# Early buffers for the first FFN weight slabs of a hybrid decoder layer, half a row tile normalised on ScalarE, and two other PSUM banks

## The edit

- The first four FFN slabs are loaded into buffers of their own (`eraw`, `ehi`, `elo`, 48 KB for each partition at the end of the region that `act` fills later). The loads stand between the last eight loads of the out projection; the high and low parts are made behind those of the slabs 28 to 31 of the out projection. The ring goes on with the slabs of the second pair of tiles.
- ScalarE normalises columns 1024 to 2047 of row tile 1, with a shift that VectorE works out in one instruction more; VectorE normalises the other half.
- In the loop over `k` ScalarE makes the high part of `hT` first and its scaling of `k + 2` behind it; neither engine splits a slab within this loop any more, and VectorE makes the four low parts of the second pair's slabs after it, ahead of the first tile sums.
- The second pair of tiles is accumulated in banks 4 and 5.

```diff
@@ -50,7 +50,8 @@
 GLU_PER = 4
 OUT0 = GLU0 + GLU_PER * 8
 OUT_PER = 8
-FFN0 = OUT0 + OUT_PER * 4
+EARLY = 4
+FFN0 = OUT0 + OUT_PER * 4 - EARLY
 FFN_PER, FFN_TURNS = 8, FT // 2
 DOWN0 = FFN0 + FFN_PER * FFN_TURNS
 DOWN_PER = 22
@@ -192,6 +193,11 @@
         qr = at("qr", o, [P, 2, TOK]); o += 2048
         assert o <= a3 + FT * 2 * TOK * 4 and a3 + FT * 2 * TOK * 4 + 4 * PAIRS <= nc.sbuf_usable_end
 
+        early = a3 + FT * TOK * 8 - 3 * EARLY * SLAB * 4
+        eraw = at("eraw", early, [P, EARLY, SLAB])
+        ehi = at("ehi", early + EARLY * SLAB * 4, [P, EARLY, SLAB], F32R)
+        elo = at("elo", early + 2 * EARLY * SLAB * 4, [P, EARLY, SLAB], F32R)
+
         bpar = at("bpar", a1, [P, 2, PAIRS, GROUP])
         bprod = at("bprod", a1 + 4096, [P, 4, PAIRS * GROUP])
         posi = at("posi", a2, [P, TOK], I32)
@@ -211,6 +217,9 @@
 
         raw_ready = [sem(f"raw_ready{s}") for s in range(RING)]
         hi_ready, lo_dve, lo_pool, slab_used = sem("hi_ready"), sem("lo_dve"), sem("lo_pool"), sem("slab_used")
+        early_ready = [sem(f"early_ready{n}") for n in range(EARLY)]
+        early_hi, early_lo, early_used = sem("early_hi"), sem("early_lo"), sem("early_used")
+        h_shift, normed_act = sem("h_shift"), sem("normed_act")
         half_done, row_free = sem("half_done"), sem("row_free")
         tile_free = [sem(f"tile_free{b}") for b in range(2)]
         rope_read, glu_a_read = sem("rope_read"), sem("glu_a_read")
@@ -377,11 +386,15 @@
                     load(i * 4 + (D_GLU0 + 16) + k, k, *late(i * 4 + (GLU0 + 16) + k))
                 sy.dma_start(gb[:, :, bass.ds(i * 512, 512)],
                              ln_rows[0:1, :, bass.ds(i * 512, 512)].to_broadcast([P, 2, 512])).then_inc(in_gb, 16)
-            with sy.Fori(0, 8) as i:
+            with sy.Fori(0, 6) as i:
                 for k in range(4):
                     load(i * 4 + D_OUT0 + k, k, *late(i * 4 + OUT0 + k))
-            for k in range(RING):
-                load(D_FFN0 + (0, 2, 1, 3)[k], k, *late(FFN0 + k))
+            for n in range(8):
+                load(D_OUT0 + 24 + n, n % RING, *late(OUT0 + 24 + n))
+                if n < EARLY:
+                    sy.wait_ge(row_free, 2 + 2)
+                    sy.dma_start(eraw[:, n:n + 1, :], slabs[D_FFN0 + n:D_FFN0 + n + 1].rearrange("a p n -> p a n")
+                                 ).then_inc(early_ready[n], 16)
             for k in range(RING):
                 load(D_FFN0 + RING + k, k, *late(FFN0 + RING + k))
             with sy.Fori(1, FFN_TURNS) as i:
@@ -738,12 +751,18 @@
                     high(i, OUT0, OUT_PER, k + RING)
             for k in range(RING):
                 high(3, OUT0, OUT_PER, k + RING)
+                ac.wait_ge(early_ready[k], 16)
+                nc.scalar.activation(ehi[:, k, :], eraw[:, k, :], ACT.Copy).then_inc(early_hi, 1)
 
             first_root()
             norm_root(0, 1)
             for k in range(RING, OUT_PER):
                 high(3, OUT0, OUT_PER, k + RING)
             norm_root(1, 2)
+            ac.wait_ge(h_shift, 1)
+            for c in (2, 3):
+                r_ = rows[:, 1, c * 512:(c + 1) * 512]
+                nc.scalar.activation(r_, r_, ACT.Identity, bias=sm[:, 1:2], scale=rstd[:, 1:2]).then_inc(normed_act, 1)
             def scale(k):
 
                 ac.wait_ge(h_psum, k // 2 + 1)
@@ -755,24 +774,24 @@
 
             for k in range(KT):
                 if k % 4 < 2:
-                    scale(k + 2)
                     ac.wait_ge(h_dve, k // 4 * 2 + k % 2 + 1)
                 else:
                     ac.wait_ge(h_act, k // 4 * 2 + k % 2 + 1)
                 nc.scalar.activation(hT[:, k, 0, :], tmp[:, k % 4, :], ACT.Copy).then_inc(h_hi, 1)
-                if k in (11, 13):
-                    high(0, FFN0, FFN_PER, RING + (k - 11) // 2)
+                if k % 4 < 2:
+                    scale(k + 2)
 
             def ffn_turn(i, first):
                 for e in range(2):
-                    if not (first and e == 0):
-                        high(i, FFN0, FFN_PER, 4 * e + RING)
-                        high(i, FFN0, FFN_PER, 4 * e + 1 + RING)
+                    def highs(k):
+                        if not (first and e == 0):
+                            high(i, FFN0, FFN_PER, 4 * e + k + RING)
+                            high(i, FFN0, FFN_PER, 4 * e + k + 1 + RING)
+                    highs(0)
 
                     ac.wait_ge(row_free, i * 4 + 11 + 2 * e)
                     nc.scalar.activation(tmp[:, 1, :], tmp[:, 0, :], ACT.Silu).then_inc(ffn_silu, 1)
-                    high(i, FFN0, FFN_PER, 4 * e + 2 + RING)
-                    high(i, FFN0, FFN_PER, 4 * e + 3 + RING)
+                    highs(2)
                     ac.wait_ge(ffn_prod, i * 2 + e + 1)
                     nc.scalar.activation(act[:, bass.ds(i * 2 + e, 1), 0, :], tmp[:, 3:4, :], ACT.Copy).then_inc(act_hi, 1)
             ffn_turn(0, True)
@@ -821,7 +840,7 @@
                              stop=(last and n == len(kts) - 1))
                 return ins
 
-            def feature_tile(bank, s, b, src, kts, first, last):
+            def feature_tile(bank, s, b, src, kts, first, last, whi=whi, wlo=wlo):
 
                 for n, kt in enumerate(kts):
                     hi = whi[:, s, (b + n) * P:(b + n + 1) * P]
@@ -1101,11 +1120,15 @@
             for t in range(2):
                 for k in range(6):
 
-                    pe.wait_ge(normed, 4 * t + k // 2 + 1)
+                    if t == 1 and k >= 4:
+                        pe.wait_ge(normed_act, 1)
+                    else:
+                        pe.wait_ge(normed, 4 * t + k // 2 + 1)
                     turn_h(k, t)
             for k in (6, 7):
 
                 pe.wait_ge((h_dve, h_act)[k - 6], 2)
+                pe.wait_ge(normed_act, 2)
                 for t in range(2):
                     turn_h(k, t)
 
@@ -1115,23 +1138,23 @@
                 if k == 0:
                     for e in range(2):
                         row_bank(8 + e)
+                    pe.wait_ge(early_lo, EARLY)
                 pe.wait_ge(h_lo, k + 1)
                 for e in range(2):
-                    if n == 0:
-                        late_low(FFN0 + 2 * h + e)
-                    ins = feature_tile(e, 2 * h + e, n, hT, (k,), k == 0, k == KT - 1)
-                    if n == 7:
-                        ins.then_inc(slab_used, 1)
-
-            def ffn_tiles(i, e0):
+                    ins = feature_tile(e, 2 * e + h, n, hT, (k,), k == 0, k == KT - 1, ehi, elo)
+                    if k == KT - 1:
+                        ins.then_inc(early_used, 1)
+
+            def ffn_tiles(i, e0, bank=0):
                 for e in range(e0, 4):
-                    row_bank(i * 4 + (8 + e))
+                    if not bank:
+                        row_bank(i * 4 + (8 + e))
                     for h in range(2):
                         k = 2 * e + h
                         late_low(i * FFN_PER + (FFN0 + k))
-                        feature_tile(e % 2, k % RING, 0, hT, range(8 * h, 8 * h + 8), h == 0, h == 1
+                        feature_tile(bank + e % 2, k % RING, 0, hT, range(8 * h, 8 * h + 8), h == 0, h == 1
                                      ).then_inc(slab_used, 1)
-            ffn_tiles(0, 2)
+            ffn_tiles(0, 2, 4)
             with pe.Fori(1, FFN_TURNS) as i:
                 ffn_tiles(i, 0)
 
@@ -1616,10 +1639,15 @@
             st.leave(3, DVE_OUT_STEPS)
             for k in range(RING):
                 out_low(3, k)
+                ve.wait_ge(early_hi, k + 1)
+                V.tensor_tensor(elo[:, k, :], eraw[:, k, :], ehi[:, k, :].bitcast(F32), ALU.subtract).then_inc(early_lo, 1)
 
             def normalise_rows(t):
 
-                for c in range(4):
+                if t == 1:
+                    V.scalar_tensor_tensor(sm[:, 1:2], moments[:, 1, 0:1], -1.0, rstd[:, 1:2], ALU.mult, ALU.mult
+                                           ).then_inc(h_shift, 1)
+                for c in range(4 if t == 0 else 2):
                     r_ = rows[:, t, c * 512:(c + 1) * 512]
                     V.tensor_scalar(r_, r_, moments[:, t, 0:1], rstd[:, t:t + 1], ALU.subtract, ALU.mult
                                     ).then_inc(normed, 1)
@@ -1628,7 +1656,6 @@
                 statistics(t)
                 inverse_root(t, 1 + t)
                 normalise_rows(t)
-                late_low(FFN0 + t, t)
 
             def scale(k):
 
@@ -1649,16 +1676,19 @@
                 h_low(k)
                 if k % 4 < 2 and k + 4 < KT:
                     scale(k + 4)
-                if k in (3, 6):
-                    late_low(FFN0 + 1 + k // 3, 1 + k // 3)
-            for k in range(2):
-                late_low(FFN0 + RING + k, k)
+            for k in range(RING):
+                late_low(FFN0 + EARLY + k, k)
 
 
             def ffn_turn(i, first):
                 def tile_sum(out_, bank, v):
 
-                    ve.wait_ge(slab_used, v + 1)
```

(10 more changed lines are left out.)

## The computation

```python
h = layer_norm(DEEPNORM_ALPHA * h + (g_ssm * ssm_out + g_mla * mla_out) @ w_out, ln1_g, ln1_b)
ffn = (silu(h @ w_ffn_gate) * (h @ w_ffn_up)) @ w_ffn_down
out = layer_norm(DEEPNORM_ALPHA * h + ffn, ln2_g, ln2_b)
# 256 tokens, model width 2048, FFN width 5632, float32;
# ahead of it: input projections, an S5 state-space branch (GLU) and latent attention (16 heads)
```

## Where the time went without the edit

| what | value |
|---|---|
| median of 3 runs | 1413.8 us (1413.75 to 1414.63) |
| the profiled execution, its own time | 1415.67 us |
| its span in the trace, granted clock | 1413.9 us, 0.995 |
| TensorE matmul busy | 1383.2 us (98%) |
| VectorE busy | 890.6 us (63%) |
| ScalarE busy | 655.2 us (46%) |
| TensorE's share of the chain that ended last | 94% |
| DMA, mean busy share of 16 engines | 54.7%, 179 GB/s |

### Profiler output for the unedited kernel

How to read it: one execution, slowest core, us unless ns; L and a number is a source line. 1 busy time by engine, 2 the same in 40 slices (tenths; PEclk the granted TensorE clock), 3 DMA queues, 4 the chain that set the end, 5 groups by cost and what they waited for, 6 DMA issues and landing times.

```text
span 1413.9 us, 24366 instructions
## 1 busy us (share of the span) xinstructions
PE 1383.2 (98%) x8784; PEld 1247.4 (88%) x8784; DVE 890.6 (63%) x1294; ACT 655.2 (46%) x920; POOL 61.8 (4%) x31
## 2 busy tenths in 40 slices
PE   7999999999999999998999999999999999999996
PEld 7999999999999999886888888888888888888884
DVE  5677756777567676557766666666666664445445
ACT  5456546465364644335544444444444443334332
POOL 1000211202111000000000000000000000000002
PEclk9999999999999999999999999999999999999998
DMA  7646444444444677554556555555555565556562
GB/s 267 197 148 177 152 135 134 134 148 134 134 147 145 211 224 236 196 167 146 183 183 199 184 194 185 193 191 182 192 191 187 189 248 193 182 190 190 168 206 89
DMA packets 80414, 252.70 MB, mean 179 GB/s; under 512 B 17664, under 2 KB 17920, under 8 KB 80256
## 3 DMA queue, kind: packets, MB, share of 16 engines
q1 hardware_dynamic: 80384, 252.31, 54.7%
HBM read 248.08 MB, written 2.10 MB: 177 GB/s over the span
## 4 chain that ended last, share of the span: by engine, by line
PE 94%; DVE 3%; SPq 1%; DMA 1%; ACT 1%; issue 0%; ACTq 0%; DVEq 0%
PE ps L829 22%; PE ps L832 12%; PE ps L818 10%; PE ps L819 9%; PE ps L820 9%; PE ps L841 8%; PE ps L842 8%; PE ps L840 8%; PE ps L946 1%; PE ps L936 1%; PE ps L972 1%; PE ps L973 1%; DVE wlo L418 1%; SPq L298 1%; DMA xrow<-x 1%; PE ps L958 1%
## 5 line engine op out<-in xcount | busy, mean ns | idle before, releaser
L418 DVE TENSOR_TENSOR wlo<-raw,whi 128x1024 fp32r<-128x1024 f32 x438 | 532.3, 1223 | 305.5 <-ACT whi L462 304.8
L462 ACT ACTIVATE whi<-raw 128x1024 fp32r<-128x1024 f32 x454 | 478.8, 1057 | 498.5 <-PE ps L842 191.4
L829 PE MATMUL ps<-hT,whi 128*128 128x512 f32 x1408 | 489.6, 391 | 2.6 <-DVE tmp L1662 1.5
L832 PE MATMUL ps<-hT,wlo 128*128 128x256 f32 x1408 | 397.0, 282 | 0.0
L829 PEld LDWEIGHTS ps<-hT,whi 128*128 128x128 f32 x1408 | 264.2, 188 | 60.3 <-DVE hT L1644 3.1
L832 PEld LDWEIGHTS ps<-hT,wlo 128*128 128x128 f32 x1408 | 266.1, 189 | 0.0
L818 PE MATMUL ps<-xT,whi 128*128 128x256 f32 x784 | 225.2, 287 | 2.9 <-ACT zT L481 2.6
L819 PE MATMUL ps<-xT,whi 128*128 128x256 f32 x784 | 219.7, 280 | 0.0
L820 PE MATMUL ps<-xT,wlo 128*128 128x256 f32 x784 | 219.6, 280 | 0.0
L818 PEld LDWEIGHTS ps<-xT,whi 128*128 128x128 f32 x784 | 148.3, 189 | 3.9 <-issue 3.2
L819 PEld LDWEIGHTS ps<-xT,whi 128*128 128x128 f32 x784 | 148.3, 189 | 0.4
(11 more groups left out here) (238 smaller groups left out, 1531.5 us busy)
## 6 DMA issues: line engine op xcount, KB each, us to landing
raw<-slabs SPq DMA_DIRECT2D x454, 512.0 KB, 3.4
xrow<-x SPq DMA_DIRECT2D x4, 512.0 KB, 6.4
rows<-x SPq DMA_DIRECT2D x4, 512.0 KB, 5.9
gb<-ln_rows SPq DMA_DIRECT2D x4, 512.0 KB, 7.2
gb<-ln_rows SPq DMA_DIRECT2D x1, 2048.0 KB, 8.0
u<-ustage SPq DMA_DIRECT2D x16, 64.0 KB, 3.5
yb<-u SPq DMA_DIRECT2D x16, 48.0 KB, 3.1
out<-rows SPq DMA_DIRECT2D x3, 256.0 KB, 2.5
```

The source lines that it names most:

```text
L418: unit.tensor_tensor(wlo[:, s, :], raw[:, s, :], whi[:, s, :].bitcast(F32), ALU.subtract).then_inc(done, 1 + empty_after)
L462: nc.scalar.activation(whi[:, s, :], raw[:, s, :], ACT.Copy).then_inc(hi_ready, 1 + empty)
L829: mm(ps[:, bank, :], hi, src[:, kt].rearrange("p a t -> p (a t)"), start=(first and n == 0), stop=False)
L832: ins = mm(ps[:, bank, TOK:512], lo, src[:, kt, 0, :], start=False, stop=done)
```

## On the chip

Run time stayed within half a per cent, down by 0.36%.

The changed kernel takes 1408.94 us in the median of 6 runs (1408.64 to 1409.98), the kernel before 1414.37 us (1413.75 to 1415.21): 5.43 us less, ratio 0.9964 with a 95% interval of 0.9952 to 0.9975. The forecast was 1408.4 us in a range of 1407.2 to 1410.4 us.

A forecast was written before the change was run, and what follows sets the result against it. TensorE was taken as the bound, held by the handover from out projection to FFN. The pass's 4.6 us plus the start's net 0.8 us gave 5.4 us off, so 1408.4 us, range 1407.2 to 1410.4 us.

The forecast's parts named there:

- The forecast of the pass, 4.6 us less: From first FFN matmul to second pair of tiles: 4.6 of about 4.8 us of waiting go, TensorE then sets the pace.
- The cause given for the pass: In the first pair's pass, about 4.8 us are waiting for hT low parts, late behind 1.22 us slab splits, and the bank.
- 2.5 us as what the two engines need: In the loop without splits, VectorE and ScalarE need about 2.5 us for four contraction tiles, TensorE 2.8.
- The order as a cost of 1.1 us: Ahead of the first FFN matmul, ScalarE copying before scaling and last transposes awaiting its second scaling give back about 1.1 us.
- The start, 0.8 us less: Ahead of the loop: 1.9 us earlier on VectorE, less about 1.1 us given back through ScalarE, net 0.8 us gained.
- forecast 1.9: VectorE ahead of the loop: 0.96 us less normalising, 0.2 more for a tiny instruction, 1.14 less without a slab split.
- The bank, forecast at the 1.54 us: Ahead of the second pair, TensorE idled 1.54 us until VectorE had summed a tile; the change gives that pair free banks.
- The added splits and loads in the out projection, free: In the out projection, a 1.22 us split barely fits VectorE's 1.57 us gap; the four extra loads have slabs of lead.

## Review

### Why the prediction was right in its sum, and where one step was not

The main cause of the 5.43 us is that TensorE stops waiting between its first FFN matmul and its second pair of tiles. That pass took 15.85 us before and takes 11.17 us now, where its 32 pairs of matmuls need 11.0 us. Another 1.04 us come from the first FFN matmul, 6.30 us behind the out projection instead of 7.34. By kernels with single parts put back, the 4.68 us of the pass are 2.40 us for VectorE's slab splits and ScalarE's old order together, 1.70 us for the bank and 0.58 us that remain, most likely for a slab split that ScalarE no longer makes near the end of the loop.

- **The forecast of the pass, 4.6 us less:** measured 4.68 us. Its reading that TensorE is the only limit left there holds: no idle time from the first FFN matmul to the end of the second pair.
- **The cause given for the pass, splits of 1.22 us standing between the low parts of hT, beside the bank:** only a part of it. With three of those splits put back in VectorE's work the changed kernel took 2.41 us more in the trace (0.96 ahead of the first matmul, 1.45 in the pass), so they count. But with ScalarE's old order alone, its scaling ahead of the high part, the pass grew by 1.59 us without any split in it. Then VectorE waited 0.66 us in every four contraction tiles for ScalarE, and four took 3.39 us where TensorE needs 2.76. The prediction took 2.5 us as what the two engines need once the splits are gone and did not see that this needs the new order as well; measured 2.64 us with it.
- **The order as a cost of 1.1 us (ScalarE now makes the high part of a tile of hT before it scales the tile two places on):** this step failed. The new order costs 0.44 us ahead of the first matmul and returns 1.59 us in the pass, 1.15 us gained. The high part of `hT` is what VectorE and TensorE wait for, and the scaling of a tile two places on is not. The prediction charged the order for the start and gave it no part in the loop, whose gain it booked under the splits. The sum came out because the change contained the new order anyway; in that the hit is luck.
- **The start, 0.8 us less:** measured 1.04 us. VectorE's first scaling came 1.82 us earlier (3.62 instead of 5.44 us behind the out projection), forecast 1.9. With VectorE normalising all of row tile 1 the start was 0.67 us longer, with a split ahead of the first scaling 0.96 us longer. The term that was too large is the 1.1 us that ScalarE's copying ahead of its scaling was to give back: 0.78 us were lost between the first scaling and the first matmul. Of them 0.44 are the order's; the other 0.34 stay lost with the old order too, where TensorE's last 20 transposes run without a wait and are the limit themselves.
- **The bank, forecast at the 1.54 us for which TensorE idled ahead of the second pair:** with the second pair in banks 4 and 5 alone, the kernel before gained 1.69 us in the trace. In the changed kernel the bank is worth more, 2.58 us of trace time and 3.7 us in the medians, since VectorE makes four low parts of slabs ahead of the tile sum: with banks 0 and 1 TensorE idled 2.41 us, and 3.2 us at half the granted clock followed.
- **The added splits and loads in the out projection, free:** right. From 640 to 651 us TensorE is busy all 11.00 us with 49 matmuls before and after, while VectorE's busy time rises from 4.42 to 7.86 us. Behind two of the early splits VectorE still waited 0.72 and 0.44 us for a ring slab's high part, behind the one between them no wait is listed, so there was next to no room left.

How far the parts add up: three of VectorE's slab splits and ScalarE's old order put back together cost 2.61 us, less than their 3.56 us one by one. Most of the difference, 0.64 us, is in the pass, because a split of 1.22 us partly fills the time in which VectorE waits for ScalarE anyway, and then costs 0.39 us. What the changed kernel gained, 5.72 us in the trace, is these 2.61, the bank's 1.69, the normalising's 0.67, and 0.75 us left over. Of these, 0.58 us are in the pass. Before, ScalarE split two slabs in its own loop (1.04 and 1.05 us, at k = 11 and 13). Comparing two kernels, one with these splits and one without, the low parts of `hT` come at the same pace up to k = 12, and only behind the split at k = 13 does VectorE wait 0.83 us for ScalarE and TensorE 0.30 us for VectorE. That points to the second split for the 0.58 us and to nothing for the first; but the two kernels differ in other things too, and the split was not put back alone. The last 0.17 us are ahead of the first matmul, where neither split stands, and their cause stays open.

### What to carry to other kernels

In a handover in which two engines feed TensorE tile by tile, add up what each needs for one round, waits for each other included, and compare it with TensorE's need for the same round: here 2.64 us ran under TensorE's 2.76, and 3.39 did not, with the same instructions in another order. Let each engine do first what another waits for, and put what is needed later, such as low parts of later weights, behind the loop. Such a move makes the tile sum late, so it goes together with free banks: the price of undoing the banks here (2.58 us) was larger than the wait that one could read before the change (1.54 us).

### What the runs showed of the hardware

With the second pair back in banks 0 and 1, TensorE had run at a granted clock of 1.00, then idled 2.41 us up to 672.62 us, then worked for 1.2 us at 0.96, and then ran at 0.50 of the full clock, the 1.2 GHz of its two levels, from 673.80 to 677.00 us; a wide matmul took 0.63 us there instead of 0.39. The kernel before, with an idle stretch of 1.54 us at the same place, kept 1.00 through it. That a clock dip would add about 1.5 us to a bank wait was not expected. The Trainium skill, page "TensorE: Matmul & The Clock Gate", section "Part 1: The HAM clock gate", has TensorE's clock gated between 1.2 and 2.4 GHz by how busy the engine has been. The 0.50 seen here agrees with that.

The length of the idle stretch does not settle whether the clock falls. Every kernel here has one near 33 us, in code that the change leaves alone. With the changed kernel's second pair in banks 0 and 1 it was 3.26 us long and the clock stayed at 1.00; with only the banks changed in the kernel before it was 2.25 us long and the mean clock from 30 to 45 us was 0.89; in the changed kernel it was 2.25 us too, at 1.00. The first two, each the first matmul behind the idle time and then the window:

```profile
33.61 0.38 PE L837 MATMUL ps<-xT,whi 128*128 128x256 f32 x1 [3.26 <-ACT zT L494]
30.00:45.00 15.00, 11.74 (x100) 11.54 (x99) 11.83 (x19) 7.08 (x9) 0.00 (x0) 1.00 0.80 274
33.03 0.38 PE L818 MATMUL ps<-xT,whi 128*128 128x256 f32 x1 [2.25 <-ACT zT L481]
30.00:45.00 15.00, 12.75 (x94) 12.55 (x93) 11.73 (x18) 7.17 (x9) 0.00 (x0) 0.89 0.82 274
```

So the dip of 3.2 us behind the bank wait, seen in one profiled execution, need not come in each. Over the ten executions of that kernel the mean granted clock was 0.994 to 0.996, over the six of the changed one 0.996 to 0.997, which fits a dip in many of them but does not show where it lies.
